# The step columns of the input projection, with tokens as the stationary operand

## The chip, the cores and the metric

The kernel runs on one core of a Trainium2 chip. The metric is the device time of one execution in microseconds; the median of the runs counts. Every time in this document is in microseconds unless it says ns. The engines are TensorE (PE; its weight loads are shown as PEld), VectorE (DVE), ScalarE (ACT), GpSimd (POOL) and SyncE (SP, which issues most transfers).

## The reference, cut to what matters

One layer of a diffusion backbone: 2048 latent tokens and 256 context tokens, width 1024. Both go through one input projection of 3600 columns. Its last 16 columns are the raw step sizes of the state-space heads (8 forward, 8 backward).

```python
q, k, v, g, z, xbc, dtf, dtb = split_proj(h @ w_in)      # 512 each for q k v g z, 1024 for xbc, 8 + 8
...
u = jax.nn.silu(short_conv(xbc, conv_w, conv_b))         # 5 taps over tokens, channel by channel
...
dt = jax.nn.softplus(raw.astype(jnp.float32) + bias.astype(jnp.float32))
return dt, dt * a
```

The steps are needed token by token (a token on each partition), the convolution channel by channel. After the mixing come a residual part and a mixture of experts, which the change does not touch.

## The kernel before

The program is a row of stages, each a block with one program per engine: modulation, projection, convolution, states, mixing, residual, routing, experts, combine. A stage ends when every engine is through and its last stores have landed.

**Projection.** Matrices are split into a high and a low part in fp32r, and a product is the sum of three terms (high by high, high by low, low by high). The tokens, normed and modulated, lie transposed in `hh` and `hl`: 128 of the 1024 features on the partitions, 8 slices `k`, and 256 tokens (a pair of tiles, `j` = 0 and 1). There are 9 pairs: 8 of latent tokens and one of context. A first pass over all pairs computes q, k and v, a second one g, z, the two halves of the channels (`ch0`, `ch1`) and the steps (`dt`), in the order of `OUTS[1]`. Outputs by token have the tokens as stationary operand (weight) and 512 columns of `w_in` moving (L608). Outputs by channel have 128 columns of `w_in` as stationary operand and 256 tokens moving (L598). The steps are made by channel too (L603): `w_dt` holds the 16 high and the 16 low columns side by side as a stationary operand of 32 columns, the high and the low tokens move, and partitions 0 to 15 and 16 to 31 of the result have to be added later.

Each output goes into one of six PSUM banks. ScalarE or VectorE copies it to SBUF (`tok`, `ch`; the steps to a piece of `ra`, L548), and counters (`eact`, `edve`, `accd`) free the bank. SP's `store` waits for all copies of a turn and then issues the steps (L457), the channels (L458) and the two token tiles (L463). TensorE also transposes the tokens of the next turn between outputs. In the second pass the context pair comes last; it needs neither g nor z, and no token store.

**Convolution.** SP issues 18 small loads, then the steps (`dtc`, 32 partitions, L774), then the channels of the first tiles (`cu`). TensorE turns the steps back: 18 tiles x 2 products with pieces of the identity, which also adds the two halves (L847; fp32, two instructions each). VectorE waits for it (`dtt`) and adds the bias (L913), and a chain of small operations of VectorE and ScalarE gives softplus, the decays and, through TensorE (L853), their sums (to L946). Only then VectorE starts the taps: 8 channel tiles, one L958 and four L961 each. ScalarE applies silu and SP stores and loads the next tile. GpSimd waits for the small loads and the steps, then loads norm rows, biases and the rest of `w_mod` for TensorE (L861), multiplies the rows by a constant (L818) and finishes the rest of the modulation.

**Mixing.** SP loads 2560 numbers per token from `by_token` into `m_tok` for each of 16 tiles; TensorE waits for them in L1296. The router products (L1626), which the rows below show too, belong to the residual stage; they have 36 columns.

Of the kernel before, what the change touches and what calls it, by code (L numbers as in the profile page):

```python
# [26 lines left out]
P = 128  # L27
# [12 lines left out]
DPROJ = 3600  # L40
NTOK = 5 * 512
NCH = 8
# [266 lines left out]
def projection(nc, kit, io, g, dram):  # L309
# [31 lines left out]
    with ExitStack() as st:  # L341
        wh, wl = g["w_high"], g["w_low"]
        wdt = kit.sb("w_dt", [P, KD, 32], F32R, stack=st)
        xt = kit.sb("xt", [P, 2, D], stack=st)
# [9 lines left out]
        ra = kit.sb("rope_sine_part", [P, 512], stack=st)  # L354

        dt = ra[0:32, 0:2 * P]
        stat = kit.sb("stat", [P, 2, 2], stack=st)
# [6 lines left out]
        ch_out = kit.landing("ch_out", 1, credit=16)  # L364
        dt_out = kit.landing("dt_out", 1, credit=16)
        whs = kit.counter("w_high_ready")
# [32 lines left out]
        def piece(n):  # L399

            c, ks = PIECES[n]
            if c == "dt":
                return raw[:, n % 2, 0:KD * 16].rearrange("p (k f) -> p k f", k=KD), wdt[:, :, 0:16], wdt[:, :, 16:32]
            return raw[:, n % 2].rearrange("p (k f) -> p k f", k=2), wh[:, PLACE[c], ks], wl[:, PLACE[c], ks]
# [12 lines left out]
        def _(sp):  # L417
# [30 lines left out]
            def store(p, turn, pair, ctx):  # L448

                if ctx and p:  # L450
                    sp.wait_ge(edve[p].sem, edve[p].at(turn, taken(p, 6, ctx)))
                    sp.wait_ge(eact[p].sem, eact[p].at(turn, taken(p, 8, ctx)))
                else:
                    sp.wait_ge(edve[p].sem, edve[p].at(turn))
                    sp.wait_ge(eact[p].sem, eact[p].at(turn))
                if p:
                    sp.dma_start(dram["dt"][:, bass.ds(pair * (2 * P), 2 * P)], dt).then_inc(dt_out.sem(0), 16)  # L457
                    sp.dma_start(dram["ch"][:, :, bass.ds(pair * (2 * P), 2 * P)].rearrange("c p t -> p c t"), ch[:]).then_inc(ch_out.sem(0), 16)  # L458
                first = (0, 3 * 512)[p]
                lo, hi = (SKIPPED[p] * 256 if ctx else 0), (3 * 512, 2 * 512)[p]  # L460
                for j in range(2):
                    if lo < hi:
                        sp.dma_start(tile_of(dram["tok"], pair * 2 + j, first + lo, first + hi), tok[:, j, lo:hi]).then_inc(tok_out.sem(j), 16)  # L463

            for j in range(2):
                sp.sem_inc(tok_out.sem(j), tok_out.credit)
            sp.sem_inc(ch_out.sem(0), ch_out.credit)
            sp.sem_inc(dt_out.sem(0), dt_out.credit)
            load_x(0, None)
# [20 lines left out]
            for j in range(2):  # L490
                sp.wait_ge(tok_out.sem(j), tok_out.at(2 * NGR - 2))
            sp.wait_ge(ch_out.sem(0), ch_out.at(NGR - 1))
            sp.wait_ge(dt_out.sem(0), dt_out.at(NGR - 1))

# [8 lines left out]
        def _(act):  # L503
# [30 lines left out]
            def body(t, p, turn, s, ctx, following):  # L534
# [3 lines left out]
                for o, (c, j) in enumerate(OUTS[p]):  # L538
                    if not (DVE_TAKES[p][o] or ctx and o < SKIPPED[p]):
                        act.wait_ge(accd[p].sem, accd[p].at(turn, number(p, o, ctx)))  # L540

                        if c[:2] == "ch":
                            act.wait_ge(ch_out.sem(0), ch_out.at(turn - 1))
                            b = 4 * int(c[2]) + 2 * j
                            m = nc.scalar.activation(ch[:, b:b + 2], acc[:, o % NB].rearrange("p (a b) -> p a b", a=2), ACT.Copy)
                        elif c == "dt":
                            act.wait_ge(dt_out.sem(0), dt_out.at(turn - 1))
                            m = nc.scalar.activation(dt, acc[0:32, o % NB, 0:2 * P], ACT.Copy)  # L548
                        else:
                            act.wait_ge(tok_out.sem(j), tok_out.at(t - 1))  # L550
                            at = {"v": 1024, "g": 0, "z": 512}[c]
                            m = nc.scalar.activation(tok[:, j, at:at + 512], acc[:, o % NB], ACT.Copy if c == "v" else ACT.Silu)
                        m.then_inc(eact[p].sem, 1)
                    if following is not None and o in TURN_X[p]:
                        modulate(t + 1, 1 - s, TURN_X[p][o], following)
# [11 lines left out]
        def _(pe):  # L567
# [19 lines left out]
            def products(t, p, turn, s, ctx, o):  # L587
# [5 lines left out]
                if c[:2] == "ch":  # L593
# [5 lines left out]
                    return m  # L599
                if c == "dt":  # L600
                    for k in range(KD):
                        for n, h in enumerate((hh, hl)):
                            m = nc.tensor.matmul(bank[0:32, 0:2 * P], wdt[:, k], h[:, s, k], start=(k == 0 and n == 0), stop=(k == KD - 1 and n == 1))  # L603
                    return m
                span = slice(j * P, (j + 1) * P)
                for k in range(KD):
                    for n, (h, high_) in enumerate(((hh, True), (hh, False), (hl, True))):
                        m = nc.tensor.matmul(bank, h[:, s, k, span], (wh if high_ else wl)[:, PLACE[c], k], start=(k == 0 and n == 0), stop=(k == KD - 1 and n == 2))  # L608
                return m
# [94 lines left out]
def convolution(nc, kit, io, g, dram):  # L704
# [7 lines left out]
    with ExitStack() as st:  # L712
# [3 lines left out]
        cb = kit.sb("cb", [P, NCH], stack=st)  # L716
        dtc = kit.sb("dt_rows", [32, NT * P], stack=st)
        raw = kit.sb("dt_raw", [P, NT, 2, SH], stack=st)
# [24 lines left out]
        raw_in = kit.landing("dt_raw_in")  # L743
        dtt = kit.counter("dt_turned")
        u_in = kit.landing("conv_in", 2, dmas=2)
# [11 lines left out]
        def _(sp):  # L757
# [15 lines left out]
            sp.dma_start(g["wn"][:, 4:8], io["ssd_norm_w"].rearrange("o (k p) -> p (o k)", p=P), allow_slow_non_contiguous=True).then_inc(one, 16)  # L773
            sp.dma_start(dtc[:], dram["dt"]).then_inc(raw_in.sem(0), 16)  # L774
            sp.wait_ge(padded.sem, padded.at(0))
# [66 lines left out]
        def _(pe):  # L842
            pe.sem_inc(mrow.sem, mrow.credit)
            pe.wait_ge(raw_in.sem(0), raw_in.at(0))
            for t in range(NT):
                for n in range(2):
                    m = nc.tensor.matmul(acc[:, 0, t * 16:(t + 1) * 16], dtc[:, t * P:(t + 1) * P], g["ident"][0:32, n * 16:(n + 1) * 16], start=(n == 0), stop=(n == 1))  # L847
            m.then_inc(dtt.sem, 1)
            pe.wait_ge(small_in.sem(0), small_in.at(0))
# [51 lines left out]
        def _(dve):  # L901
            dve.sem_inc(tap.sem, tap.credit)
            dve.wait_ge(small_in.sem(0), small_in.at(0))
            dve.wait_ge(dtt.sem, dtt.at(0))
            count = [0]
# [6 lines left out]

            step(nc.vector.tensor_tensor(y[:], acc[:, 0, 0:NT * 16].rearrange("p (t d h) -> p t d h", t=NT, d=2), bias[:].unsqueeze(1).to_broadcast([P, NT, 2, SH]), ALU.add))  # L913

# [1313 lines left out]
def program(nc, io):  # L2228
# [3 lines left out]
    def scratch(name, shape):  # L2232
        return nc.dram_tensor(name, shape, F32).ap()
    dram = {
        "tok": scratch("by_token", (NT, P, NTOK)),
        "dt": scratch("steps_by_channel", (32, NT * P)),
        "ch": scratch("by_channel", (NCH, P, NT * P)),
# [93 lines left out]
```

## Time and profile before

| | |
|---|---|
| median of 3 runs | 2827.84 us (2824.32 to 2827.92) |
| the profiled execution: its own time | 2824.32 us |
| its span | 2822.7 us |
| mean granted clock of TensorE | 0.921 of 2.4 GHz |
| TensorE busy | 2286.8 us (81%), VectorE 1475.7, ScalarE 1009.1, GpSimd 569.1 |

The granted clock of a stretch is given as a share of full speed: 1.00 is 2.4 GHz, 0.50 is 1.2 GHz. Matmuls are pipelined: the time from one start to the next is what an instruction costs in a row, not its shown duration. An idle time with a releaser names what ended it.

### The profile page before, as it was taken

To read this page: it belongs to the slowest core of one execution; us is meant where nothing else is said; L and a number is where in the kernel's file an instruction comes from. 1 tells how busy PE (TensorE), PEld (TensorE's weight loads), DVE (VectorE), ACT (ScalarE), POOL (GpSimd) and SP (SyncE) were. 2 spreads that over 40 slices of the span, in tenths; PEclk is the share of its full clock that TensorE was granted. 3 is DMA by queue.
4 is the path that set the end of the run, shared out by engine and by line. 5 is a ranking of instruction groups with operands and counts; after the bars stand their busy time and mean duration, and the time that the engine had idled before them with its cause. 6 is when DMAs were issued, how large, how long until landed. Compare 5 with 4: busy or idle time off the path is not lost. (4 is left out here: it accounts for less than half of the span.)

```text
span 2822.7 us, 36050 instructions
## 1 busy us (share of the span) xinstructions
PE 2286.8 (81%) x11656; PEld 1870.7 (66%) x11657; DVE 1475.7 (52%) x1668; ACT 1009.1 (36%) x1343; POOL 569.1 (20%) x610
## 2 busy tenths in 40 slices
PE   5899998999966456777769980699999999999850
PEld 2688878999963145656558870577777777787740
DVE  2333331111107956999954434176566656547858
ACT  2433333222212201111122221176466646447732
POOL 0000000000003345666611115110000000001136
PEclk8899999999987779999989985799999999999985
DMA  7222242212136687343334323388687867668969
GB/s 254 75 90 89 89 136 81 90 45 76 61 101 262 235 289 274 126 155 131 123 107 149 141 98 97 134 299 279 225 297 268 287 234 266 224 207 292 360 220 370
DMA packets 294414, 517.63 MB, mean 183 GB/s; under 512 B 32800, under 2 KB 207296, under 8 KB 290112
## 3 DMA queue, kind: packets, MB, share of 16 engines
q1 hardware_dynamic: 259040, 394.81, 40.6%
q0 software_dynamic: 19200, 63.49, 6.5%
q10 hardware_dynamic: 16128, 58.73, 5.2%
q8 instruction: 27, 0.44, 0.1%
q14 instruction: 19, 0.16, 0.0%
HBM read 408.14 MB, written 108.84 MB: 183 GB/s over the span
## 5 line engine op out<-in xcount | busy, mean ns | idle before, releaser
L2114 DVE TENSOR_TENSOR e_w_low<-e_w_whole,e_w_high 128x2048 fp32r<-128x2048 f32 x186 | 417.9, 2288 | 129.2 <-ACT e_w_high L2067 129.2
L2067 ACT ACTIVATE e_w_high<-e_w_whole 128x2048 fp32r<-128x2048 f32 x186 | 345.5, 1908 | 45.6 <-DVE e_y L2132 45.6
L2020 PE MATMUL e_pG<-e_w_high,e_xT 128*128 128x512 f32 x768 | 304.9, 397 | 1.2 <-ACT e_xT L2060 1.2
L2021 PE MATMUL e_pG<-e_w_low,e_xT 128*128 128x512 f32 x768 | 304.8, 397 | 0.0
L608 PE MATMUL proj_acc<-w_high,hT_high 128*128 128x512 f32 x672 | 265.9, 396 | 6.9 <-DVE hT_low L643 5.7
L608 PE MATMUL proj_acc<-w_high,hT_low 128*128 128x512 f32 x672 | 263.1, 392 | 0.0
L608 PE MATMUL proj_acc<-w_low,hT_high 128*128 128x512 f32 x672 | 262.8, 391 | 0.0
L2039 PE MATMUL e_pY<-e_w_high,e_hT 128*128 128x512 f32 x768 | 224.8, 405 | 0.0
L2024 PE MATMUL e_pG<-e_w_high,e_xT 128*128 128x512 f32 x768 | 194.7, 395 | 0.0
L2020 PEld LDWEIGHTS e_pG<-e_w_high,e_xT 128*128 128x128 f32 x768 | 144.9, 189 | 36.5 <-issue 1.6
L2021 PEld LDWEIGHTS e_pG<-e_w_low,e_xT 128*128 128x128 f32 x768 | 145.1, 189 | 35.2
L2024 PEld LDWEIGHTS e_pG<-e_w_high,e_xT 128*128 128x128 f32 x768 | 144.3, 188 | 34.9
L2039 PEld LDWEIGHTS e_pY<-e_w_high,e_hT 128*128 128x128 f32 x768 | 142.9, 191 | 34.5 <-issue 0.2
L598 PE MATMUL proj_acc<-hT_high,w_high 128*128 128x256 f32 x576 | 165.1, 287 | 0.6 <-DVE w_low L650 0.6
L598 PE MATMUL proj_acc<-hT_low,w_high 128*128 128x256 f32 x576 | 163.8, 284 | 0.0
L598 PE MATMUL proj_acc<-hT_high,w_low 128*128 128x256 f32 x576 | 163.6, 284 | 0.0
L304 POOL TENSOR_TENSOR stat<-stat,eps 128x1 f32<-128x1 f32 x36 | 10.5, 292 | 725.5 <-ACT xn L512 725.5
L522 ACT ACTIVATE hT_whole<-xT,cols 128x128 f32<-128x128 f32 x288 | 104.5, 469 | 144.1 <-PE xT L577 142.8
L608 PEld LDWEIGHTS proj_acc<-w_high,hT_high 128*128 128x128 f32 x672 | 127.1, 189 | 35.9 <-DVE hT_low L643 6.1
L1608 PE MATMUL r_py<-r_w_high,r_yT 128*128 128x512 f32 x512 | 145.8, 402 | 1.1 <-DVE r_w_low L1680 1.1
L608 PEld LDWEIGHTS proj_acc<-w_high,hT_low 128*128 128x128 f32 x672 | 126.8, 189 | 27.0
L608 PEld LDWEIGHTS proj_acc<-w_low,hT_high 128*128 128x128 f32 x672 | 127.1, 189 | 25.6
(286 smaller groups left out, 4252.2 us busy)
## 6 DMA issues: line engine op xcount, KB each, us to landing
e_w_whole<-in_moe_w_gate_dram SPq DMA_DIRECT2D x64, 1024.0 KB, 7.2
e_w_whole<-in_moe_w_up_dram SPq DMA_DIRECT2D x64, 1024.0 KB, 10.2
e_w_whole<-in_moe_w_down_dram SPq DMA_DIRECT2D x64, 1024.0 KB, 7.6
rows_done<-e_y ACTq DMA_DIRECT2D x48, 512.0 KB, 7.0
m_tok<-by_token SPq DMA_DIRECT2D x16, 1280.0 KB, 6.7
xt<-in_x_dram SPq DMA_DIRECT2D x32, 512.0 KB, 5.6
wm_rest<-in_w_mod_dram POOLq DMA_DIRECT2D x8, 2048.0 KB, 12.7
by_token<-tok SPq DMA_DIRECT2D x16, 768.0 KB, 5.6
```

The lines of the kernel that those rows point to most:

```text
L304: nc.gpsimd.tensor_tensor(out, ssq, g["eps"][:, EPS_OF[count]:EPS_OF[count] + w], ALU.add).then_inc(eps_added.sem, 1)
L522: m = nc.scalar.activation(hraw[:, k], xT[:, k], ACT.Identity, bias=g["cols"][:, 0, k, c:c + 1], scale=g["cols"][:, 1, k, c:c + 1])
L598: m = nc.tensor.matmul(bank[:, b * 2 * P:(b + 1) * 2 * P], a[:, PLACE[c], k, w], h[:, s, k], start=(k == 0 and n == 0), stop=(k == KD - 1 ...
L608: m = nc.tensor.matmul(bank, h[:, s, k, span], (wh if high_ else wl)[:, PLACE[c], k], start=(k == 0 and n == 0), stop=(k == KD - 1 and n = ...
L1608: m = nc.tensor.matmul(py[:, s, n], yT[:, s, part, k], with_[:, k, n * 512:(n + 1) * 512], start=(k == 0 and part == 0 and with_ is wh), s ...
L2020: nc.tensor.matmul(pG[:, half], xT[:, 0, k], wh[:, half, w], start=(k == 0), stop=False)
L2021: nc.tensor.matmul(pG[:, half], xT[:, 0, k], wl[:, half, w], start=False, stop=False)
L2024: m = nc.tensor.matmul(pG[:, half], xT[:, 1, k], wh[:, half, k * 512:(k + 1) * 512], start=False, stop=(k == KD - 1))
L2039: m = nc.tensor.matmul(pY[:, n], hT[:, part, k], with_[:, 2, c0:c0 + 512], start=(k == 0 and part == 0 and with_ is wh), stop=(k == DE // ...
L2067: nc.scalar.activation(wh[:, third, part], raw[:, third, part], ACT.Copy).then_inc(whs.sem, 1)
L2114: nc.vector.tensor_tensor(wl[:, third, part], raw[:, third, part], wh[:, third, part].bitcast(F32), ALU.subtract).then_inc(wls.sem, 1)
```

## The change

The steps are now made by token. `w_dt` becomes two tiles, `dh` and `dl`, of 16 columns. For each of the two token tiles of a pair, the tokens are the stationary operand and 16 columns move, with the three terms of the other outputs. One copy brings the 2 x 16 columns to `tok[:, :, 1024:1040]`, and they leave with the token store, in rows of `by_token` that are 16 numbers longer (2576). The context pair now has a token store of these 16 columns. The separate store, its counter and the scratch tensor go. In the convolution the steps are loaded straight into `raw`, the products of L847 go, and VectorE waits for the load.

```diff
-NTOK = 5 * 512
+NTOK = 5 * 512 + 16
...
-        wdt = kit.sb("w_dt", [P, KD, 32], F32R, stack=st)
+        dh = kit.sb("w_dt_high", [P, KD, 16], F32R, stack=st)
+        dl = kit.sb("w_dt_low", [P, KD, 16], F32R, stack=st)
...
-                    sp.dma_start(dram["dt"][:, bass.ds(pair * (2 * P), 2 * P)], dt).then_inc(dt_out.sem(0), 16)
...
-                lo, hi = (SKIPPED[p] * 256 if ctx else 0), (3 * 512, 2 * 512)[p]
+                lo, hi = (SKIPPED[p] * 256 if ctx else 0), (3 * 512, 2 * 512 + 16)[p]
                 for j in range(2):
-                    if lo < hi:
-                        sp.dma_start(tile_of(dram["tok"], pair * 2 + j, first + lo, first + hi), tok[:, j, lo:hi]).then_inc(tok_out.sem(j), 16)
+                    sp.dma_start(tile_of(dram["tok"], pair * 2 + j, first + lo, first + hi), tok[:, j, lo:hi]).then_inc(tok_out.sem(j), 16)
...
-                            act.wait_ge(dt_out.sem(0), dt_out.at(turn - 1))
-                            m = nc.scalar.activation(dt, acc[0:32, o % NB, 0:2 * P], ACT.Copy)
+                            for jj in range(2):
+                                act.wait_ge(tok_out.sem(jj), tok_out.at(t - 1))
+                            m = nc.scalar.activation(tok[:, :, 1024:1040], acc[:, o % NB, 0:32].rearrange("p (a b) -> p a b", a=2), ACT.Copy)
...
-                if c == "dt":
+                for jj in (range(2) if c == "dt" else (j,)):
+                    span = slice(jj * P, (jj + 1) * P)
                     for k in range(KD):
-                        for n, h in enumerate((hh, hl)):
-                            m = nc.tensor.matmul(bank[0:32, 0:2 * P], wdt[:, k], h[:, s, k], start=(k == 0 and n == 0), stop=(k == KD - 1 and n == 1))
-                    return m
...
+                        for n, (h, high_) in enumerate(((hh, True), (hh, False), (hl, True))):
+                            if c == "dt":
+                                m = nc.tensor.matmul(bank[:, jj * 16:(jj + 1) * 16], h[:, s, k, span], (dh if high_ else dl)[:, k], start=(k == 0 and n == 0), stop=(k == KD - 1 and n == 2))
...
-            sp.dma_start(dtc[:], dram["dt"]).then_inc(raw_in.sem(0), 16)
+            sp.dma_start(raw[:].rearrange("p t d h -> p t (d h)"), dram["tok"][:, :, 5 * 512:NTOK].rearrange("t p f -> p t f")).then_inc(raw_in.sem(0), 16)
...
-            pe.wait_ge(raw_in.sem(0), raw_in.at(0))
-            for t in range(NT):
-                for n in range(2):
-                    m = nc.tensor.matmul(acc[:, 0, t * 16:(t + 1) * 16], dtc[:, t * P:(t + 1) * P], g["ident"][0:32, n * 16:(n + 1) * 16], start=(n == 0), stop=(n == 1))
-            m.then_inc(dtt.sem, 1)
...
-            dve.wait_ge(dtt.sem, dtt.at(0))
+            dve.wait_ge(raw_in.sem(0), raw_in.at(0))
...
-            step(nc.vector.tensor_tensor(y[:], acc[:, 0, 0:NT * 16].rearrange("p (t d h) -> p t d h", t=NT, d=2), bias[:].unsqueeze(1).to_broadcast([P, NT, 2, SH]), ALU.add))
+            step(nc.vector.tensor_tensor(y[:], raw[:], bias[:].unsqueeze(1).to_broadcast([P, NT, 2, SH]), ALU.add))
```

## Rows read from the trace of the kernel before

**Rows 1.** The page's 40 slices: TensorE's busy share in tenths.
```profile
PE   5899998999966456777769980699999999999850
```

**Rows 2.** Windows: stretch, length, engines' busy time (instructions), granted clock, DMA share, GB/s.
```profile
502.00:744.00 242.00, 242.00 (x1604) 222.66 (x1602) 26.70 (x30) 69.92 (x146) 8.34 (x20) 1.00 0.19 66
...
876.50:1002.00 125.50, 63.62 (x127) 26.24 (x125) 106.91 (x41) 34.43 (x36) 45.74 (x22) 0.77 0.63 232
```

**Rows 3.** Timeline of TensorE around the steps' block: start, us, engine, line, operation.
```profile
453.38 0.28 PE L598 MATMUL proj_acc<-hT_high,w_low 128*128 128x256 f32 x1
453.50 0.28 PE L603 MATMUL proj_acc<-hT_high,w_dt 128*32 128x256 f32 x1
...
455.32 0.40 PE L608 MATMUL proj_acc<-w_high,hT_high 128*128 128x512 f32 x1
```

**Rows 4.** Timeline of TensorE: the turning products, and router products with what follows.
```profile
840.95 15.54 PE L847 MATMUL dt_sums<-ident,dt_rows 32*128 32x16 f32 x72 [22.07 <-DMA dt_rows<-steps_by_channel]
...
1483.16 1.87 PE L1626 MATMUL r_pl<-r_wr,r_hT 128*128 128x36 f32 x16
1484.87 1.07 PE L1595 MATMUL r_pT<-ident,r_y 128*128 128x128 f32 x8
```

**Rows 5.** Instructions of single lines: duration in ns, shortest/median/longest, and first and last start.
```profile
L603 PEld LDWEIGHTS proj_acc<-hT_high,w_dt x72: 107/108/112, 453.4 to 818.4; 128*32 128x32 f32 x72
...
L598 PEld LDWEIGHTS proj_acc<-hT_high,w_high x576: 186/192/337, 413.9 to 816.4; 128*128 128x128 f32 x192
```

**Rows 6.** Windows: the last router blocks, and the turning products.
```profile
1683.40:1691.00 7.60, 7.13 (x34) 6.87 (x32) 0.25 (x2) 1.02 (x1) 0.00 (x0) 0.50 0.17 69
841.00:856.50 15.50, 15.48 (x72) 15.37 (x72) 0.00 (x0) 0.00 (x0) 5.53 (x7) 0.50 1.01 411
```

**Rows 7.** Timeline of TensorE at gaps, in the mixing and the convolution stage.
```profile
1121.09 0.49 PE L1310 MATMUL m_bank<-m_tok,m_sT 128*128 128x128 f32 x2 [2.17 <-DVE m_sT L1465]
...
1123.88 1.06 PE L1318 MATMUL m_bank<-m_tok,m_kd 128*128 128x128 f32 x8
1127.47 0.90 PE L1296 MATMUL m_bank<-ident,m_tok 128*128 128x128 f32 x3 [2.54 <-DMA m_tok<-by_token]
...
940.64 6.79 PE L861 MATMUL mod_rows<-wm_rest,c_lat 128*128 128x512 f32 x9 [5.99 <-DMA wm_rest<-in_w_mod_dram]
```

**Rows 8.** Windows of 1 us where the granted clock changes.
```profile
1126.00:1127.00 1.00, 0.00 (x0) 0.00 (x0) 1.00 (x5) 0.00 (x0) 0.04 (x1) 0.97 0.94 383
...
1130.00:1131.00 1.00, 1.00 (x5) 0.84 (x4) 0.88 (x4) 0.07 (x1) 0.00 (x0) 0.82 0.06 16
...
946.00:947.00 1.00, 1.00 (x4) 0.52 (x3) 0.86 (x2) 0.00 (x0) 1.00 (x1) 0.98 0.10 41
```

**Rows 9.** Timeline of VectorE: the first operation, the stalled one, its like, the first tap.
```profile
856.60 0.46 DVE L913 TENSOR_TENSOR dt_y<-dt_sums,dt_bias 128x288 f32<-128x288 f32 x1 [44.57 <-PE dt_sums L847]
859.39 3.92 DVE L916 TENSOR_SCALAR dt_z<-dt_r 128x288 f32<-128x288 f32 x1 [2.33 <-ACT a_log L874]
...
866.32 0.31 DVE L920 TENSOR_SCALAR dt_r<-dt_raw 128x288 f32<-128x288 f32 x1
...
876.49 1.48 DVE L958 TENSOR_SCALAR cv<-cu,cw,cb 128x2308 f32<-128x2308 f32 x1
```

**Rows 10.** Timeline of GpSimd from 850 us.
```profile
855.15 8.00 POOL L818 TENSOR_SCALAR nrow<-nrow 128x3072 f32<-128x3072 f32 x1 [9.41 <-DMA bm_rest<-in_b_mod_dram]
```

**Rows 11.** DMA issues from 815 to 900 us: KB each, us from issue to landing.
```profile
cu<-by_channel SPq DMA_DIRECT2D x3, 1024.0 KB, 9.7
...
dt_rows<-steps_by_channel SPq DMA_DIRECT2D x1, 288.0 KB, 6.1
...
cw<-in_ssd_conv_w_dram SPq DMA_DIRECT2D x5, 4.0 KB, 2.8
...
wn<-in_ssd_norm_w_dram SPq DMA_DIRECT2D x1, 2.0 KB, 5.4
```

**Rows 12.** Waits from 800 to 1500 us: waiter, releaser, us in total, times, longest.
```profile
PE m_bank L1296 <- DMA m_tok<-by_token: 34.8, 15, 9.2
```

More of the change, by code:

```diff
@@ L354, in projection @@
         ra = kit.sb("rope_sine_part", [P, 512], stack=st)
-        dt = ra[0:32, 0:2 * P]
         stat = kit.sb("stat", [P, 2, 2], stack=st)
@@ L364, in projection @@
         ch_out = kit.landing("ch_out", 1, credit=16)
-        dt_out = kit.landing("dt_out", 1, credit=16)
         whs = kit.counter("w_high_ready")
@@ L402, in piece @@
             if c == "dt":
-                return raw[:, n % 2, 0:KD * 16].rearrange("p (k f) -> p k f", k=KD), wdt[:, :, 0:16], wdt[:, :, 16:32]
+                return raw[:, n % 2, 0:KD * 16].rearrange("p (k f) -> p k f", k=KD), dh[:], dl[:]
             return raw[:, n % 2].rearrange("p (k f) -> p k f", k=2), wh[:, PLACE[c], ks], wl[:, PLACE[c], ks]
@@ L467, in _ @@
             sp.sem_inc(ch_out.sem(0), ch_out.credit)
-            sp.sem_inc(dt_out.sem(0), dt_out.credit)
             load_x(0, None)
@@ L490, in _ @@
             for j in range(2):
-                sp.wait_ge(tok_out.sem(j), tok_out.at(2 * NGR - 2))
+                sp.wait_ge(tok_out.sem(j), tok_out.at(2 * NGR - 1))
             sp.wait_ge(ch_out.sem(0), ch_out.at(NGR - 1))
-            sp.wait_ge(dt_out.sem(0), dt_out.at(NGR - 1))
         @block.gpsimd
@@ L599, in products @@
                     return m
-                if c == "dt":
+                for jj in (range(2) if c == "dt" else (j,)):
+                    span = slice(jj * P, (jj + 1) * P)
                     for k in range(KD):
-                        for n, h in enumerate((hh, hl)):
-                            m = nc.tensor.matmul(bank[0:32, 0:2 * P], wdt[:, k], h[:, s, k], start=(k == 0 and n == 0), stop=(k == KD - 1 and n == 1))
-                    return m
[L605 to L608, printed above, removed]
+                        for n, (h, high_) in enumerate(((hh, True), (hh, False), (hl, True))):
+                            if c == "dt":
+                                m = nc.tensor.matmul(bank[:, jj * 16:(jj + 1) * 16], h[:, s, k, span], (dh if high_ else dl)[:, k], start=(k == 0 and n == 0), stop=(k == KD - 1 and n == 2))
+                            else:
+                                m = nc.tensor.matmul(bank, h[:, s, k, span], (wh if high_ else wl)[:, PLACE[c], k], start=(k == 0 and n == 0), stop=(k == KD - 1 and n == 2))
                 return m
@@ L716, in convolution @@
         cb = kit.sb("cb", [P, NCH], stack=st)
-        dtc = kit.sb("dt_rows", [32, NT * P], stack=st)
         raw = kit.sb("dt_raw", [P, NT, 2, SH], stack=st)
@@ L743, in convolution @@
         raw_in = kit.landing("dt_raw_in")
-        dtt = kit.counter("dt_turned")
         u_in = kit.landing("conv_in", 2, dmas=2)
@@ L2235, in program @@
         "tok": scratch("by_token", (NT, P, NTOK)),
-        "dt": scratch("steps_by_channel", (32, NT * P)),
         "ch": scratch("by_channel", (NCH, P, NT * P)),
```

## The prediction

> **What bounds the kernel now.** I read the page's slices first, then the stages around the change by windows, then single rows. The slices [rows 1] show TensorE at eight or nine tenths from the second slice to the eleventh (to 776 us, the projection), and at four to seven in the stages behind it. The windows [rows 2] split this up. In the second projection pass TensorE is busy 242.00 of 242.00 us at a granted clock of 1.00, while VectorE has 26.7 us of work, ScalarE 70 us and DMA a share of 0.19. So every microsecond put into a TensorE block of this pass lengthens the pass. Behind it only a small TensorE block runs from 841 to 856.5 us, at clock 0.50, with DMA full [rows 6]. From 876.5 to 1002 us VectorE is busy 106.9 of 125.5 us: the convolution's taps are the stage's chain. The change touches one block on each side of this border.
>
> **Projection: the block that is replaced.** The old block is 16 products a turn, with a 128x32 weight and 256 moving columns. It starts at 453.50 and the next block at 455.32 [rows 3]: 1.82 us, 0.114 us each. There are 9 such turns. The new block turns the operands round: 2 tiles x 8 slices x 3 terms = 48 products, each with its own 128x128 weight load (the token block is now the weight) and only 16 moving columns.
>
> No row shows this form in fp32r. The nearest rows are products with the same weight load and few columns. Eight router products (16 instructions, 36 columns, L1626) take 1.71 us at clock 1.00, from 1483.16 to 1484.87: 107 ns each [rows 4]. So the load, not the columns, sets the pace. Does an fp32r load cost as much? A 128x128 one of L598 lasts 192 ns, and a 128x32 one of L603 lasts 108 ns [rows 5]. 84 ns for 96 columns is 0.875 ns a column, hence about 107 ns for 128 columns. Bounds: below, 56 ns, half of it, if an fp32r load needed one cycle a column (the 84 ns speak against it); above, 120 ns, the distance from one L598 product to the next instruction (453.38 to 453.50 [rows 3]). I take 107 ns, since the router rows have few columns too: 48 x 0.107 = 5.14 us a turn. Against 1.82 that is +3.31 us, x9 = **+29.8 us** (at 56 ns +7.8, at 120 ns +35.5).
>
> The Trainium skill (TensorE: Matmul & The Clock Gate, "Back-to-back issue gap") gives about 81 ns for a sustained load-and-product pair of 128 columns. By it the block would be an estimated 3.9 us and the term +18.6 us. The trace's rows of this kernel show 107 ns, so they decide.
>
> **The clock.** The pass runs at 1.00 now. What does a block like the new one do to it? A TensorE without a gap at such work stays at half clock: the 72 instructions of L847 (16 columns) from 840.95 take 15.54 us at 0.50 to the end, and the last two router blocks 7.1 us busy at 0.50 [rows 4, 6]. The reverse is only seen with gaps. TensorE ended at 1124.94 and the clock fell just before 1127, 2.0 us later, though VectorE worked on [rows 7, 8]. But a gap of 2.17 us before 1121.09 did not bring it down, and the 1.7 us of router products at 1483 ran at full clock throughout (107 ns to the end) [rows 4, 7]. The new block is 5.1 us without a break, longer than all these, and of the kind that never raised the clock. I take it that the clock falls in every turn.
>
> The price: fall at the middle between 2.2 us into the block and its end, 3.7 us; the remaining 1.4 us at full clock then take twice that (L847: 216 ns an instruction), +1.4 us. Then wide products begin at half clock. Two rows say when it comes back: work resumed at 1127.47 and the clock rose between 1130 and 1131 (about 2.7 us); it resumed at 940.64 and was back at 946 (5.4 us) [rows 7, 8]. I take 4 us, of which half, 2.0 us, is lost. 1.4 + 2.0 = 3.4 us a turn; x9 less the return of the last turn (nothing wide follows) = **+28.6 us**. Bounds: 0 if it stays, 1.3 x 8 = 11 if it falls only at the block's end and returns after 2.7 us, and 40 if it falls at 2.2 us and mostly returns late.
>
> **Around the block in the projection.** ScalarE's copy of the block changes from 32x256 to 128x32, and waits for the stores of the previous turn as the z copy before it did, so that wait is over. Nothing is queued behind it but the squares of the next turn, on an engine with a quarter of the pass busy. The store of the steps leaves SP's queue and its bytes ride in the token store (4160 instead of 4096 bytes a partition), under a DMA share of 0.19 [rows 2]: no cost; without that cover, the 0.3 us of a small issue less and 64 bytes a partition more. In the context turn two small stores now stand behind the channel store. SP waits for all of them before the next stage. Small transfers land 2.8 us after their issue [rows 11], and the channel store needs its own time anyway: 0 to +2, I take **+1**.
>
> **Convolution stage: what is removed.** The 36 turning products (72 instructions) are gone. They ran from 840.95 to 856.5 and VectorE's first operation waited for them until 856.60 [rows 4, 9]. Now VectorE waits for the load alone. The old load landed 6.1 us after its issue, at 841; the new one has 2304 pieces of 64 bytes. The five loads of 1024 four-byte pieces ahead of it land in 2.8 us each, and the last small load, issued just ahead of the steps, in 5.4 us [rows 11]. Scaled by pieces, 2.3 x 2.8 = 6.3 us: 841 again, 1 us either way. SP's and GpSimd's queues behind it (the first channel loads, landing 9.7 us after their issue; the modulation loads, which wait for the steps' landing too) keep their times.
>
> So VectorE starts 15.6 us earlier. Its chain to the first tap takes 856.60 to 876.49 = 19.9 us, of which 3.6 are a stall: L916 took 3.92 us, where the same form in L920 took 0.31, and ended at 863.31, when GpSimd's 8.00 us operation from 855.15 ended (863.15) [rows 9, 10]. That operation hangs on loads issued after 841 and keeps its place. The chain now passes L916 around 844 without the stall and reaches the first tap (L958, of the same kind) at 841 + 16.3 = 857.3, inside GpSimd's operation. If it is held as L916 was, it ends at about 863.5 instead of 877.97: **-14 us**. If not, the whole 19.2 us are won; if the landing is 2 us late, the stall hides it and -14 stays. Behind it the taps are VectorE's own chain (106.9 of 125.5 us); ScalarE has 34.4 us of work there and TensorE 63.6 [rows 2], so that neither takes over. Bounds: -12 to -19.
>
> **Row pitch.** Rows of by_token grow from 10240 to 10304 bytes. TensorE waited 34.8 us in 15 waits for m_tok [rows 12]. The rows are 0.6% longer and no byte more is read: nothing, or at most a tenth of these waits, 3.5; I take +1.
>
> **The sum.** 29.8 + 28.6 + 1 - 14 + 1 = +46.4 us on the profiled execution (span 2822.7, time 2824.32): 2870.7. That run is the lowest of three, 3.5 us under the median of 2827.84; so 2874 as a median. The measurement of this kernel can't tell changes within 0.2%, 5.7 us, from none.
>
> **The rivals.**
>
> *The clock holds.* If the clock follows only whether TensorE has work, the gapless block keeps 1.00 and the 28.6 us fall away: 2827.8 + 17.8 = 2846. For it: each fall of these rows follows a gap, and the pass has none. Against it: gapless L847 never got full clock in 15.5 us. The Trainium skill (same page, "Why this matters for your kernels") says to keep TensorE busy without gaps to get and hold the full clock, which would be this case; rows 6 disagree on the getting. 16%.
>
> *Loads at one cycle a column, faster than before.* The place is the weight load of the 48 products. At 56 ns the block is 2.7 us, +7.8 us in all, and short enough to keep the clock, as the gap of 2.17 us did. With -14 and +2: -4, 2824; with the 19 us, 2819. It decides for faster below about 50 ns a pair, or below 75 ns with the full 19 us. Against it stand the 84 ns between 32 and 128 columns. 7%.
>
> *The gain behind the border is lost.* If the 64-byte pieces land late, beyond 855, or the first channel loads behind them on the same queue do, the taps start where they did: 2874 + 14 = 2888. For it: pieces of 64 bytes, 18 times as narrow a read as any large load. Against it: the four-byte pieces ahead land in 2.8 us. 9%.
>
> *As forecast*: 66%; something else 2%.
>
> **Numbers.** Predicted 2874. The forecast's own range is 2852 to 2894: the clock term from 11 to 40, the load from 107 to 120 ns, the gain from 12 to 19. The clock rival, 2846 with 2840 to 2855, joins it from below; from 2842 to 2890 no more than 2 in 10 stays out. Slower 0.89 (forecast, clock and lost gain rivals, less a little), same 0.04, faster 0.07 (the load rival).
>
> **What would show it.** The block between the last L598 product and the next L608 lasts 5.1 us if the clock holds, 6 to 8 if it falls in it; more than 110 or less than 100 ns an instruction at clock 1.00 would show the load term wrong. Windows over the pass show a clock of about 0.85 to 0.9, against 1.00 if the rival holds, and the first L608 products after the block at twice their distance. L913 starts some 15 us closer to the last product of the projection; L916 falls to 0.3 us; L958 of the first tile is stretched to about 6 us by GpSimd. The forecast is wrong if the clock stays, if the loads overlap, or if the taps don't start earlier.

## The result, and the profile after

| | before | after |
|---|---|---|
| median (4 runs each, same chip) | 2827.57 us (2824.32 to 2827.92) | 2875.83 us (2873.09 to 2877.56) |
| span of the profiled execution | 2822.7 us | 2866.6 us |

The kernel became slower: ratio 1.017, 95% interval 1.0155 to 1.0184, +48.3 us by the medians. The profiled spans differ by 43.9 us; the 4.4 us between the two are not in the pair of profiles, as the profiled execution of the kernel after was shorter than its seven other runs on record (spans of 2870.0 to 2875.9 us). Predicted were 2874 (2842 to 2890), by +46.4 us.

First, the borders of the stages say where the time went. Each stage begins with a load of its own on SP's queue. Timeline of SP, kernel before (start, us, engine, line, operation): first load of the convolution, and of the states.
```profile
824.89 3.27 SPq L762 DMA_DIRECT2D cw<-in_ssd_conv_w_dram  x5
...
1002.50 0.35 SPq L1028 DMA_DIRECT2D s_kv<-by_token  x1
```
The same two of the kernel after, and ahead of them the new token store of the context pair:
```profile
881.87 1.80 SPq L459 DMA_DIRECT2D by_token<-tok  x2
...
886.86 3.44 SPq L754 DMA_DIRECT2D cw<-in_ssd_conv_w_dram  x5
...
1047.86 0.35 SPq L1015 DMA_DIRECT2D s_kv<-by_token  x1
```

| stage | before | after | difference |
|---|---|---|---|
| up to the convolution | 824.9 | 886.9 | +62.0 |
| convolution | 177.6 | 161.0 | -16.6 |
| states | 87.3 | 83.6 | -3.7 |
| mixing | 340.5 | 341.5 | +1.0 |
| residual to the last store of the output | 1389.4 | 1390.6 | +1.3 |

The states' code is the same in all kernels of this study, and the stage took 83.6 to 89.2 us in their profiles; its -3.7 is inside that spread. The sum of the table is +44.0. The second pass itself begins alike in both profiles: its first steps' block starts at 453.50 before and at 453.32 after. In other profiles of this study the pass begins up to 3.8 us later with the same code ahead of it, which moves the start of the convolution as well.

**The block.** Timeline of TensorE, kernel after, around the steps' block of the second turn (answers to [rows 3]):
```profile
508.34 0.28 PE L593 MATMUL proj_acc<-hT_high,w_low 128*128 128x256 f32 x1
508.46 0.17 PE L600 MATMUL proj_acc<-w_dt_high,hT_high 128*128 128x16 f32 x1
...
508.72 0.26 PE L600 MATMUL proj_acc<-w_dt_high,hT_high 128*128 128x16 f32 x1
508.83 0.26 PE L600 MATMUL proj_acc<-w_dt_low,hT_high 128*128 128x16 f32 x1
...
512.13 0.36 PE L600 MATMUL proj_acc<-w_dt_high,hT_high 128*128 128x16 f32 x1
512.35 0.36 PE L600 MATMUL proj_acc<-w_dt_low,hT_high 128*128 128x16 f32 x1
...
515.33 0.77 PE L602 MATMUL proj_acc<-w_high,hT_high 128*128 128x512 f32 x1
...
519.11 0.40 PE L602 MATMUL proj_acc<-w_high,hT_high 128*128 128x512 f32 x1
519.34 0.39 PE L602 MATMUL proj_acc<-w_low,hT_high 128*128 128x512 f32 x1
```
Read the distances between starts. At 508.7 a product comes every 0.11 us, at 512.1 every 0.22: the clock fell in between. The block took 515.33 - 508.46 = 6.87 us, where it took 1.82. The wide products from 515.33 begin slow as well (0.77 us shown) and are back at a distance of 0.23 at 519.11. Windows of the kernel after, in the columns of [rows 2], give the clock itself:
```profile
511.00:512.00 1.00, 1.00 (x11) 1.00 (x11) 0.00 (x0) 0.00 (x0) 0.00 (x0) 1.00 0.00 0
512.00:513.00 1.00, 1.00 (x7) 1.00 (x7) 0.00 (x0) 0.00 (x0) 0.00 (x0) 0.50 0.00 0
...
518.00:519.00 1.00, 1.00 (x4) 0.78 (x3) 0.00 (x0) 0.00 (x0) 0.00 (x0) 0.58 1.03 348
519.00:520.00 1.00, 1.00 (x6) 0.81 (x5) 0.00 (x0) 0.00 (x0) 0.00 (x0) 1.00 1.09 371
...
563.59:842.44 278.85, 278.85 (x1763) 257.08 (x1762) 26.71 (x30) 69.26 (x145) 8.40 (x20) 0.93 0.17 57
```
TensorE is busy 1.00 of 1.00 us in both windows at 511 and 512, and the clock halves between them: no gap came first. It is back within the window at 518. It is so in each of the eight turns of latent tokens: the fall comes 2.8 to 4.3 us into the block (3.6 in the mean), the return 3.0 to 5.9 us behind its end (4.5 in the mean), and the blocks last 6.2 to 7.6 us, 6.80 in the mean. In the short turn of the context tokens the clock falls too, 3.3 us into the block. The last row of the windows is five whole turns, still 100% busy, at 0.93 where [rows 2] had 1.00.

**Behind the border.** Timeline of VectorE, kernel after (answers to [rows 9]):
```profile
902.35 0.46 DVE L900 TENSOR_TENSOR dt_y<-dt_raw,dt_bias 128x288 f32<-128x288 f32 x1 [33.30 <-DMA dt_raw<-by_token]
905.15 0.31 DVE L903 TENSOR_SCALAR dt_z<-dt_r 128x288 f32<-128x288 f32 x1 [2.33 <-ACT a_log L861]
...
918.63 1.48 DVE L945 TENSOR_SCALAR cv<-cu,cw,cb 128x2308 f32<-128x2308 f32 x1
920.27 8.37 DVE L948 SCALAR_TENSOR_TENSOR cv<-cu,cw,cv 128x2308 f32<-128x2308 f32 x1 [0.15 <-DVE cv L945]
928.79 8.16 DVE L948 SCALAR_TENSOR_TENSOR cv<-cu,cw,cv 128x2308 f32<-128x2308 f32 x3 [0.15 <-DVE cv L948]
```
and of GpSimd (answers to [rows 10]):
```profile
919.07 8.89 POOL L810 TENSOR_SCALAR nrow<-nrow 128x3072 f32<-128x3072 f32 x1 [11.97 <-DMA bm_rest<-in_b_mod_dram]
```
From the stage's start VectorE's first operation comes after 15.5 us (902.35 - 886.86), where it was 31.7; the first tap after 31.8, where it was 51.6. The operation on `dt_z` takes 0.31 us instead of 3.92. But the second tap of the first tile takes 8.37 us, and the next three take 8.16 us together. It lies beside GpSimd's 8.89 us and ends with it, at 928.6 against 927.96. So of 19.8 us at the first tap, 14.8 are left at the end of the first tile's taps (50.1 us after the stage's start instead of 64.9, which the kernel before shows so):
```profile
880.90 8.94 DVE L961 SCALAR_TENSOR_TENSOR cv<-cu,cw,cv 128x2308 f32<-128x2308 f32 x3 [0.15 <-DVE cv L961]
```

### The profile page after: what moved, and what is told of

It reads as the page before. It is cut to its first block and busy times, and to the rows that moved or that the text cites. A ratio compares the mean times of both kernels' runs of the same rounds, so it can differ in the third digit from the quotient of the medians.

```text
span 2866.6 us, 36466 instructions
## 1 busy us (share of the span) xinstructions
PE 2353.3 (82%) x11872; PEld 1934.3 (67%) x11873; DVE 1478.6 (52%) x1668; ACT 1008.4 (35%) x1343; POOL 569.1 (20%) x610
## 5 line engine op out<-in xcount | busy, mean ns | idle before, releaser
L602 PE MATMUL proj_acc<-w_high,hT_high 128*128 128x512 f32 x672 | 272.8, 406 | 6.9 <-DVE hT_low L637 5.7
L2026 PEld LDWEIGHTS e_pY<-e_w_high,e_hT 128*128 128x128 f32 x768 | 143.6, 192 | 34.8
L632 DVE TENSOR_SCALAR xn<-xt,stat 128x1024 f32<-128x1024 f32 x36 | 27.1, 754 | 251.1 <-POOL stat L306 251.1
```

Source lines behind the costliest of these rows:

```text
L632: nc.vector.tensor_scalar(xn[:, j], xt[:, j], stat[:, j, 1:2], float(D) ** 0.5, ALU.mult, ALU.mult).then_inc(xnorm.sem, 1)
L2026: m = nc.tensor.matmul(pY[:, n], hT[:, part, k], with_[:, 2, c0:c0 + 512], start=(k == 0 and part == 0 and with_ is wh), stop=(k == DE // ...
```

## The experiments

Each kernel was run with the kernel before on the same chip. Unless it says otherwise a diff is against the kernel after.

### One part undone: the turning products come back

```diff
+            pe.wait_ge(raw_in.sem(0), raw_in.at(0))
+            for t in range(NT):
+                for n in range(2):
+                    m = nc.tensor.matmul(acc[:, 0, t * 16:(t + 1) * 16], g["ident"][0:32, :], g["ident"][0:32, n * 16:(n + 1) * 16], start=(n == 0), stop=(n == 1))
+            m.then_inc(dtt.sem, 1)
...
+            dve.wait_ge(dtt.sem, dtt.at(0))
```
The products multiply pieces of the identity, and nobody reads their result; only their time and the wait for them come back.

> The changed kernel with the 36 turning products of the convolution stage put back at their old place, on constant data; their result is not used, and VectorE's first operation waits for them as before. Theory (the stage's gain is VectorE's earlier start behind these products): they take 15.5 us at clock 0.50 again, VectorE starts 15.5 us later, and the kernel is 14 to 16 us slower than the changed one, about 2890. Rival (the gain of 16.6 us between the starts of the convolution and the states stage comes from the load or the stores, or the taps would wait for their tiles anyway): 2876, within 3 us of the changed kernel.

Measured: 2891.49 us (2887.19 to 2892.36), ratio to before 1.0225 (1.0208 to 1.0242), 15.7 us more than the kernel after. The convolution stage is back at 178.5 us. Timeline of this kernel, TensorE and VectorE:
```profile
902.68 15.54 PE L840 MATMUL dt_sums<-ident 32*128 32x16 f32 x72 [20.39 <-DMA dt_raw<-by_token]
```
```profile
918.36 0.46 DVE L907 TENSOR_TENSOR dt_y<-dt_raw,dt_bias 128x288 f32<-128x288 f32 x1 [47.65 <-PE dt_sums L840]
921.16 6.62 DVE L910 TENSOR_SCALAR dt_z<-dt_r 128x288 f32<-128x288 f32 x1 [2.33 <-ACT a_log L867]
```
The 15.5 us of products and the stall on `dt_z` return together (6.62 us here, to 927.78; GpSimd's operation ends at 927.62). The gain behind the border is that of the removed products.

### The clock: the same products, not in one block

Each of the 48 products stands behind one of the 48 products with 256 moving columns of the last channel output; neither their number nor their weights change.
```diff
                             for n, (a, h) in enumerate(((wh, hh), (wh, hl), (wl, hh))):
                                 m = nc.tensor.matmul(bank[:, b * 2 * P:(b + 1) * 2 * P], ...)
+                                if steps is not None:
+                                    x, high_ = ((hh, True), (hh, False), (hl, True))[n]
+                                    md = nc.tensor.matmul(steps[:, b * 16:(b + 1) * 16], x[:, s, k, b * P:(b + 1) * P], (dh if high_ else dl)[:, k], start=(k == 0 and n == 0), stop=(k == KD - 1 and n == 2))
```

> The changed kernel with the same 48 products of 16 columns a turn, but each one behind a product of 256 columns of the last channel output instead of in a block of their own. Theory (clock): half of the projection's 62 us is the clock that falls in each block; among wide products it holds, the pass runs at 1.00, the 48 loads still cost 107 ns each, and the kernel is 26 to 32 us faster than the changed one, about 2847. Rival (the small products cost that much themselves, or the fall comes from something else in the turn): 2876. A second rival (a load hides behind a wide product in front of it): clearly under 2840.

Measured: 2845.74 us (2844.39 to 2849.8), ratio to before 1.0061 (1.0044 to 1.0077), 30 us less than the kernel after. Windows of this kernel: one turn, and the pass.
```profile
451.76:503.62 51.86, 51.86 (x355) 48.09 (x354) 5.34 (x6) 13.67 (x29) 1.68 (x4) 1.00 0.18 62
...
441.50:857.50 416.00, 412.58 (x2887) 386.14 (x2885) 41.91 (x47) 102.53 (x219) 11.87 (x28) 1.00 0.18 60
```
The same work is done at 1.00 throughout. One turn of each kernel makes the whole account. Windows of the kernel before and, below it, of the kernel after:
```profile
501.87:550.23 48.36, 48.36 (x322) 44.50 (x320) 5.34 (x6) 13.96 (x29) 1.68 (x4) 1.00 0.19 66
```
```profile
453.32:508.46 55.14, 55.14 (x354) 50.79 (x353) 5.34 (x6) 13.90 (x29) 1.66 (x4) 0.94 0.17 58
```
The turn takes 48.36 us before, 51.86 interleaved and 55.14 after (56.7 to 56.8 in two of the turns). The products therefore cost 3.5 us a turn at full clock, x9 = 31.5 us. (The interleaved kernel's first load of the convolution comes at 860.28, 35.4 us later than before; its pass began 3.8 us later, which the turns leave out.) The rest of the +62.0, some 30.5 us, is the clock. The half-clock stretches of the eight turns say the same: six of 6.8 us and two of 10.2 us, of which half is lost, are 30.7 us. The context turn's block, 7.22 us instead of some 5.3 at full clock, adds 2; the sum is near the 30.5. The two terms are of one size, as forecast, and neither would have been seen from a count of instructions.

### Shorter blocks

The two token tiles' products are separated: 24 behind the sixth output, 24 at the old place.
```diff
-                for jj in (range(2) if c == "dt" else (j,)):
+                for jj in (tiles if c == "dt" else (j,)):
...
+                    if p and o == 5:
+                        free(p, turn, 8, ctx)
+                        products(t, p, turn, s, ctx, 8, (0,))
```

> The changed kernel with the same 48 products a turn, in two blocks of 24: the first tile's behind the sixth output of the turn, the second tile's at the end. Theory (clock, by how long such a block is): a block of 2.6 us is at the edge, since the two-term blocks of 3.5 us still brought the clock down in every turn and the gap of 2.17 us in the kernel before did not; I expect it to fall in some of the 18 blocks and the kernel at about 2862. If it never falls, 2847 as interleaved; if it falls each time, 2876. Rival (what brings the clock down is the number of such products in a turn, not their being in one block): 2876 with a fall in each turn.

Measured: 2861.59 us (2858.58 to 2864.69), ratio to before 1.0132 (1.0116 to 1.0147). A block is 2.60 us long, and the clock fell at 9 of the 18, for 3.4 us each time. In seven of the nine it fell only 0.3 to 1.2 us after the block's end, when wide products ran. Windows over the pass of this kernel:
```profile
443.00:862.00 419.00, 419.00 (x2818) 390.20 (x2818) 40.69 (x46) 102.10 (x215) 11.86 (x28) 0.96 0.17 58
```
Of these blocks half kept the clock and half did not. With 14 us less than the kernel after, halving the block halves what the clock costs. The number of products is the same, so that this part cannot be the loads.

### Fewer products: two terms of 32 columns

`w_dt` keeps its high and low columns side by side, both move at once, and VectorE adds the halves behind the border: 32 products a turn instead of 48.
```diff
+                if c == "dt":
+                    for jj in range(2):
+                        for k in range(KD):
+                            for n, h in enumerate((hh, hl)):
+                                m = nc.tensor.matmul(bank[:, jj * 32:(jj + 1) * 32], h[:, s, k, jj * P:(jj + 1) * P], wdt[:, k], start=(k == 0 and n == 0), stop=(k == KD - 1 and n == 1))
+                    return m
...
+            nc.vector.tensor_tensor(raw[:].rearrange("p t d h -> p t (d h)"), both_raw[:, :, 0], both_raw[:, :, 1], ALU.add).then_inc(added.sem, 1)
```

> The changed kernel with 32 products a turn instead of 48: the 16 high and 16 low columns move together (32 columns) against the high and the low tokens, and VectorE adds the two halves behind the load in the convolution stage (one more operation of 0.5 us). Theory (the load sets the pace): 16 loads less a turn are 16 x 0.107 x 9 = 15.4 us less, whatever the columns; the block is 3.4 us at full clock. If the clock still falls in every turn, about 2858; if a block of 3.4 us keeps it, about 2832. Rival (columns set the pace): 48 x 16 and 32 x 32 columns are no gain, 2876 or more.

Measured: 2844.82 us (2840.34 to 2848.18), ratio to before 1.0054 (1.0037 to 1.007); between the two expected values. Windows over the pass of this kernel:
```profile
443.00:849.00 406.00, 406.00 (x2685) 376.15 (x2683) 40.68 (x46) 102.80 (x217) 11.77 (x28) 0.96 0.18 60
```
The block takes 3.49 us, 109 ns a product: the pace is the same with 32 columns as with 16, so the columns do not set it. That the load does is argued from the load durations in [rows 5]; every row with this pace has a weight of 128 columns, and no run here varies the weight's width. The clock fell in all eight full turns, but in five of them only 0.1 to 1.2 us after the block's end, when wide products ran, and in six for no longer than 3.4 us. That costs 1.7 us in each of these six turns, where the kernel after pays 3.4 and more; in the other two the clock was down for 6.8 us. The sum fits: 1.67 us for the longer block and 1.7 for the clock give 3.37; the turn takes 51.75 us against 48.36, +3.39. I had taken falling as a yes or no; its price depends on how long the half clock lasts.

### Nearly none: six products a turn

Only the first of the 8 slices of the features is used, so seven eighths of the steps' sum are left out.
```diff
-                    for k in range(KD):
+                    slices = range(1) if c == "dt" else range(KD)
+                    for k in slices:
...
```

> The changed kernel with only slice 0 of the features in the steps' block, 6 products a turn instead of 48; seven eighths of the sum over features are left out. Theory: the block is 0.64 us, the clock holds, the projection is 9 x 1.2 = 11 us shorter than in the kernel before, and with the convolution's 16 us the kernel takes about 2800. Rival (the projection's loss is outside the block, in waits for the copy or the stores): well above 2800, up to 2850.

Measured: 2798.26 us (2795.41 to 2803.45), ratio to before 0.9895 (0.9878 to 0.9913). Windows of this kernel over the pass:
```profile
439.00:814.00 375.00, 370.34 (x2505) 343.84 (x2503) 41.55 (x47) 102.98 (x218) 11.87 (x28) 1.00 0.20 68
```
With blocks of 0.59 us the projection is 9.8 us shorter than before, and the convolution takes 164.8 us, 12.8 less than before. It is a bound: had the steps cost nothing in the projection, this change would have been worth some 30 us. All of the loss sits in the block. The convolution took 161.0, 163.6, 164.7, 163.6 and 164.8 us in the five profiles with the steps loaded by token (after, and the runs above without the turning products), 163.5 in the mean: 14.1 less than 177.6.

### The pitch of the rows alone

The kernel before with rows of `by_token` that are 16 numbers longer, and nothing else.
```diff
-NTOK = 5 * 512
+NTOK = 5 * 512 + 16
```

> The kernel before with rows of by_token of 2576 instead of 2560 numbers and nothing else. Theory (the pitch costs the mixing's loads nothing to a little): 0 to +3 us, 2827 to 2831. Rival (unaligned rows slow every load of these tiles): +5 us or more, and TensorE's wait for m_tok grows.

Measured: 2826.23 us (2823.0 to 2830.21, 11 runs) against 2826.76 (15 runs), ratio 0.9999 (0.999 to 1.0008). Waits of this kernel from the stage of the states on (as [rows 12]):
```profile
PE m_bank L1296 <- DMA m_tok<-by_token: 18.1, 10, 9.7
```
and of the kernel after, over its mixing stage:
```profile
PE m_bank L1283 <- DMA m_tok<-by_token: 12.0, 8, 8.9
```
The waits were 34.8 us in [rows 12]. They move between profiles and do not reach the time. The longer rows cost nothing that can be measured.

### The second tap: GpSimd's multiplication goes to ScalarE

```diff
-            nc.gpsimd.tensor_scalar(nrow[:], nrow[:], float(D) ** 0.5, None, ALU.mult).then_inc(gained.sem, 1)
...
+            act.wait_ge(m_in.sem(0), m_in.at(0))
+            nc.scalar.activation(nrow[:], nrow[:], ACT.Copy, scale=float(D) ** 0.5).then_inc(gained.sem, 1)
```

> The changed kernel, but GpSimd's multiplication of the norm rows is done by ScalarE behind its decay tables. Theory (in the changed kernel the second tap of the first tile, 8.4 us instead of 2.6, is held by that operation): the tap takes 2.6 us, and the kernel is 4 to 6 us faster than the changed one, about 2871. Rival (the tap is slow for another reason, such as the full DMA at that time): 2876 and the tap at 8 us again.

Measured: 2868.78 us (2863.51 to 2875.94), ratio to before 1.0151 (1.0133 to 1.017), 7 us less than the kernel after by the medians, where 4 to 6 were expected. Timeline of VectorE, this kernel, second tap:
```profile
920.37 2.62 DVE L949 SCALAR_TENSOR_TENSOR cv<-cu,cw,cv 128x2308 f32<-128x2308 f32 x1 [0.15 <-DVE cv L946]
```
2.62 instead of 8.37 us: it was GpSimd's operation that held it, for 5.8 us. The convolution takes 157.4 us instead of 161.0, so that not all of it reaches the stage's end. The Trainium skill (GPSIMD Engine Reference, "Key points") says that GpSimd shares its SBUF interfaces with VectorE, with contention when VectorE's instruction has two SBUF inputs or is in a two-port mode. The trace agrees: this tap reads `cu` and `cv`, and the tap with one input, which started 0.4 us ahead of GpSimd, was through in 1.48 us. But the number of inputs is not all: the operation on `dt_z` has one input too, and it took 3.92 us beside GpSimd in the kernel before and 6.62 in the one with the turning products back, where it started after GpSimd's. Whether it ran in such a mode no row shows, nor whether the tap escaped by its inputs or by having started first.

### The gain without the change

If the gain behind the border is only that the taps start earlier, the kernel before can have it too: VectorE does the taps of the first tile before the steps' chain, while TensorE turns the steps back, and ScalarE does that tile's silu between its own operations of the chain. Against the kernel before:
```diff
+            silu_of(0, 0, 0)
...
+            taps(0, 0, 0)
...
-            with dve.Fori(0, NCH // 2) as i:
+            taps(1, 0, 1)
+            with dve.Fori(1, NCH // 2) as i:
```

> The kernel before (steps by channel, turning products in place), but VectorE does the five taps of the first channel tile ahead of the steps' chain, and ScalarE its silu in the middle of the chain. Theory (the stage's time is VectorE's work behind a wait): VectorE fills the wait for the turning products with 13.4 us of taps that need no steps; the first tile lands at about 845 us, GpSimd's 8 us operation holds the last tap and hides part of it: 9 to 12 us faster than before, about 2817. Rival (the taps are held by the loads and stores of their tiles, so an earlier start is given back): within 3 us of 2827.

Measured: 2809.53 us (2807.91 to 2815.05), ratio 0.9942 (0.9928 to 0.9955), 17.2 us less than before, and more than the 9 to 12 expected. In the profile the convolution stage is 13.7 us shorter (163.9 against 177.6). Timeline of VectorE in this kernel:
```profile
846.33 1.60 DVE L926 TENSOR_SCALAR cv<-cu,cw,cb 128x2308 f32<-128x2308 f32 x1 [31.65 <-DMA cu<-by_channel]
847.97 10.60 DVE L929 SCALAR_TENSOR_TENSOR cv<-cu,cw,cv 128x2308 f32<-128x2308 f32 x4
859.33 0.46 DVE L941 TENSOR_TENSOR dt_y<-dt_sums,dt_bias 128x288 f32<-128x288 f32 x1 [0.76 <-PE dt_sums L847]
...
862.12 4.44 DVE L944 TENSOR_SCALAR dt_z<-dt_r 128x288 f32<-128x288 f32 x1 [2.33 <-ACT a_log L874]
```
The first tile's taps are over at 858.57, and 0.76 us later the turned steps are there: the taps fill the wait for them nearly whole. GpSimd's operation, from 857.93 to 866.40, did not hold the last tap as expected, but `dt_z`, which took 4.44 us and ended at 866.56. Together with the move of that operation to ScalarE:

> As the one with the first taps early, and GpSimd's multiplication of the three norm rows (8.0 us) is done by ScalarE behind its decay tables. Theory (a two-input or a fast operation of VectorE is held while GpSimd's operation runs): another 4 to 6 us less, about 2812. Rival (VectorE was not held by GpSimd): equal to the one before it.

Measured: 2806.94 us (2805.32 to 2808.92), ratio 0.9935 (0.9921 to 0.9948). This is the fastest kernel of the study that computes everything, 19.8 us under the kernel before and 69 under the kernel after. By the medians the second step adds 2.6 us, less than the two kernels' runs spread (7.1 and 3.6 us) and less than the 4 to 6 expected. In the profiles it does what was expected: `dt_z` takes 0.31 us again, and the stage 158.4 us instead of 163.9.

### The change, made so that the clock holds

The two terms of 32 columns, in two blocks of 16 products as in the halved kernel, and the multiplication on ScalarE; the diffs are those above.

> The idea of the change in its cheapest form that I have: 32 products a turn (high and low columns together), in two blocks of 16, and GpSimd's multiplication of the norm rows on ScalarE. Theory: blocks of 1.7 us keep the clock, so the projection pays for loads alone, 9 x (32 x 0.107 - 1.82) = 14.4 us, and the stage behind it gives back 16 to 17 and some 5 from the rows on ScalarE: about 2821. Rival (the clock falls with the number of such products, however they are spread): 2835 or more, with falls in the pass.

Measured: 2822.93 us (2818.38 to 2829.12, 11 runs) against 2826.14 (14 runs), ratio 0.9989 (0.998 to 0.9998). Windows of this kernel over the pass:
```profile
443.00:840.00 397.00, 393.28 (x2711) 366.69 (x2710) 40.70 (x46) 103.47 (x218) 11.84 (x28) 1.00 0.19 64
```
Blocks of 1.71 us keep the clock, in all 18 cases. What is left is the loads: 2 x 1.71 against 1.82 us, +1.6 a turn. That eats most of the gain of the convolution stage (158.9 us here). What is left, 3.2 us by the medians with an interval that ends just below 1, is a small gain at most.

## Why the prediction was right

By the prediction's own terms, on the profiled executions:

| term | forecast | measured | from |
|---|---|---|---|
| loads, 9 turns | +29.8 | +31.5 | turn of the interleaved kernel less turn of before, 3.5 x 9 |
| clock | +28.6 | +30.7 | the rest of the stage's start, +62.0 |
| context store and stage's end | +1 | -0.2 | last product of the pass to the first load: 6.1 us after, 6.3 before |
| convolution | -14 | -16.6 (-14.1 in the mean of five) | stage lengths |
| pitch | +1 | 0 | pitch alone |
| sum | +46.4 | +43.9 spans, +48.3 medians | |

**The loads.** The step from eight fp32 products with 36 columns to an fp32r product with 16 held: 109.5 ns between starts at full clock against 107 forecast, and 109 with 32 columns. The working behind the 107 had slips that did not show: 0.875 ns a column for 128 columns is 112 ns, not 107 (it would have given +32.0), and half of 107, the bound of one cycle a column, is 53 ns, not 56. In the rival with fast loads, 75 ns with the full 19 us is no clear gain either: by the measure that gave 50 ns it would be some 64. The bound of one cycle a column is out. The estimate from the Trainium skill (TensorE: Matmul & The Clock Gate, "Back-to-back issue gap"), 81 ns and +18.6 us, is 13 us short; the measurement decides.

**The clock.** It fell in every turn, without a gap ahead of it, so the rival in which it holds is out: the windows at 511 and 512 us show TensorE fully busy on both sides of the fall. The Trainium skill (the same page, "Why this matters for your kernels") recommends work without gaps to hold full clock. This block shows that being busy was not enough with 16 columns a product, while the same products mixed with wide ones kept 1.00. The parts of the price were near: the fall 3.6 us into the block (forecast 3.7), 1.5 us lost in the block (6.80 - 48 x 0.1095; forecast 1.4), the return 4.5 us behind it (forecast 4), of which half, 2.2 us, is lost (forecast 2.0). That makes 3.7 us a turn, not 3.4, and most of the missing 2 us of the term.

**The convolution.** The first operation came 16.2 us closer to the stage's start (forecast 15.6 from the products alone), the stall of 3.6 us on `dt_z` went, and GpSimd's operation took part of the gain back. Here the instruction was another than I said. I had the first tap stretched to about 6 us. It was done in its usual 1.48 us, though GpSimd began 0.4 us after it, and the second tap was stretched, to 8.37. The size was that of the forecast, 5.8 us against some 4.7, and the turned kernel and the one with the multiplication on ScalarE show both causes by themselves. The load of 2304 pieces landed in 5.0 us (6.3 forecast, 6.1 for the old one): the rival of late pieces is out. The -16.6 of the pair is 2.5 us more than the mean of the five profiles, so that the term's miss below may be no more than the scatter of one profile.

**What the text had wrong.** It said 0.85 to 0.9 for the clock over the pass; it was 0.93, although the prediction's own terms said otherwise: 2.9 us of half clock in the block's tail and 4 behind it, in a turn of 55 us, are 0.94. That figure had not been worked out from them. The pitch's +1 is nothing, and -3.7 us in the states, within what this stage varies by, were not in the sum, nor +1.0 and +1.3 in the two rows below it. The terms are off by +1.7, +2.1, -1.2, -2.6 and -1 us, and with those of the untouched stages they leave -2.5. Errors of both signs cancelled, so the sum is better than its parts, and that is luck.

**What stays open.** Between 1.7 us, where no block lost the clock, and 3.5 us, where each did, the 2.6 us blocks lost it half of the time; what decides for a single one was not tried. Nor was it tried which side of these products brings the clock down, their few columns or their dense weight loads; no run separates the two. The early taps gave 17.2 us where removing the turning products gave 14 to 16; the profiled spans of that pair differ by less (2822.7 and 2813.4, the latter from the slowest of the kernel's five runs). The stage accounts for 13.7 us, and the other 3.5 have no place.

## What to carry to other kernels

Turning the operands round to get an output's layout for free is paid in weight loads: count the products with a weight of full width (here 109 ns each, with 16 columns or with 32), and set them against the products that they replace. Then ask whether the new block is long and thin enough to bring the clock down, because the wide products behind it pay too; break it up, or mix it with wide products, and look at the granted clock in windows of a microsecond, since TensorE's busy share stays 100% throughout. And before moving work across a border to free an engine, see whether the engine's other work behind the border can simply go first: that gave 17 us here, where the best form of the change gave some 3.

## What the runs showed of the hardware that I had not expected

TensorE's clock, at 1.00 and with TensorE never idle, fell in a block of products with 16 or 32 moving columns of 3.5 us (8 of 8) or more and in half of those of 2.6 us, and in none of 1.7 us. The fall can come after such a block has ended: in the kernel with two terms it hit the wide products 0.1 to 1.2 us behind it in five of eight turns, and behind the 2.6 us blocks in seven of the nine falls. GpSimd's multiplication of 128x3072 numbers stretched a tap of VectorE with two inputs from 2.62 to 8.37 us, to within 0.7 us of GpSimd's end, and an operation of 0.31 us with one input to 3.92, 4.44 and 6.62 us in three kernels, each time to GpSimd's end.
